# SwiGLU blocks of a hybrid decoder trunk: ten of eleven chunk pairs in a seven-product block scheme, with the norm's factor put on behind the product

**Profiler page.** The page is one execution under the profiler, slowest core; times in us unless marked ns, Lnnn a source line. Parts: engine busy times, 40 slices in busy tenths (PEclk is TensorE's granted clock), DMA queues, the critical chain, the costliest instruction groups (busy, mean ns, idle before and its releaser), DMA issues.

```text
span 1433.1 us, 18980 instructions
## 1 busy us (share of the span) xinstructions
PE 1416.5 (99%) x7282; PEld 1165.9 (81%) x7282; DVE 980.5 (68%) x1289; ACT 699.4 (49%) x1116; POOL 253.3 (18%) x278
## 2 busy tenths in 40 slices
PE   8999999999999999999999999999999999999999
PEld 7878888778888888888888877777788888888887
DVE  4797877875697888433487756779544988887231
ACT  5566666654445446422233357778324455455121
POOL 4324334101200000000100008776203000000000
PEclk9999999999999999999999999999999999999999
DMA  8200010311332332232232233332222432221322
GB/s 334 102 30 31 30 60 2 118 60 66 107 122 91 116 118 88 89 116 90 89 118 88 88 120 119 117 118 89 88 89 88 147 118 104 91 95 64 118 91 86
DMA packets 27461, 139.51 MB, mean 97 GB/s; under 512 B 2672, under 2 KB 3440, under 8 KB 17136
## 3 DMA queue, kind: packets, MB, share of 16 engines
q1 hardware_dynamic: 24640, 127.54, 25.5%
q10 hardware_dynamic: 2736, 10.81, 2.1%
HBM read 136.18 MB, written 2.16 MB: 97 GB/s over the span
## 4 chain that ended last, share of the span: by engine, by line
PE 91%; DVE 3%; ACT 3%; POOL 1%; issue 1%; DMA 0%; SPq 0%; ACTq 0%; DVEq 0%; POOLq 0%
PE ps L631 16%; PE ps L633 16%; PE ps L632 16%; PE ps L789 7%; PE ps L787 7%; PE ps L788 7%; PE ps L1045 5%; PE ps L1229 3%; PE ps L1023 2%; PE ps L1003 2%; PE ps L1281 1%; PE ps L768 1%; PE ps L912 1%; PE ps L947 1%; PE ps L948 1%
## 5 line engine op out<-in xcount | busy, mean ns | idle before, releaser
L1870 DVE TENSOR_TENSOR wl<-wraw,wh 128x2048 fp32r<-128x2048 f32 x77 | 176.6, 2294 | 159.6 <-ACT wh L1326 159.6
L1326 ACT ACTIVATE wh<-wraw 128x2048 fp32r<-128x2048 f32 x77 | 147.1, 1911 | 174.4 <-PE ps L633 172.0
L787 PE MATMUL ps<-wh,mix_hi 128*128 128x512 f32 x448 | 174.4, 389 | 0.0
L789 PE MATMUL ps<-wh,mix_lo 128*128 128x512 f32 x448 | 174.3, 389 | 0.0
L788 PE MATMUL ps<-wl,mix_hi 128*128 128x512 f32 x448 | 174.3, 389 | 0.0
L631 PE MATMUL ps<-xh,wh 128*128 128x512 f32 x384 | 152.4, 397 | 0.0
L633 PE MATMUL ps<-xh,wl 128*128 128x512 f32 x384 | 149.7, 390 | 0.0
L632 PE MATMUL ps<-xl,wh 128*128 128x512 f32 x384 | 149.6, 390 | 0.0
L631 PE MATMUL ps<-hidden_hi,wh 128*128 128x512 f32 x352 | 139.4, 396 | 0.0
L633 PE MATMUL ps<-hidden_hi,wl 128*128 128x512 f32 x352 | 137.1, 390 | 0.0
L632 PE MATMUL ps<-hidden_lo,wh 128*128 128x512 f32 x352 | 137.1, 389 | 0.0
(11 more groups left out here) (354 smaller groups left out, 3048.9 us busy)
## 6 DMA issues: line engine op xcount, KB each, us to landing
wraw<-wstream SPq DMA_DIRECT2D x95, 1024.0 KB, 4.9
wx<-wstream SPq DMA_DIRECT2D x16, 1024.0 KB, 6.8
rowc<-cum_rows ACTq DMA_DIRECT2D x16, 512.0 KB, 3.6
cw<-cw_in SPq DMA_DIRECT2D x1, 4096.0 KB, 14.0
xT<-xT_in SPq DMA_DIRECT2D x8, 256.0 KB, 6.6
part<-xT_in ACTq DMA_DIRECT2D x1, 2048.0 KB, 10.3
out<-xT SPq DMA_DIRECT2D x8, 256.0 KB, 6.4
wraw<-wstream SPq DMA_DIRECT2D x2, 512.0 KB, 8.8
```

The costliest lines, as they stand in the source:

```text
L787: mm(o, x, hi[:, :, w], start=start and k == 0, stop=False, skip_group_check=True)
L789: ins = mm(o, xl_, hi[:, :, w], start=False, stop=k == 3, skip_group_check=True)
L1326: A(wh[:, n % 2, :], wraw[:, n % 2, :], ACT.Copy).then_inc(hi_done, 1)
L1870: TTo(wl[:, s, :], wraw[:, s, :], wh[:, s, :].bitcast(F32), ALU.subtract).then_inc(lo_done, 1)
```

**Starting point.**

- median of 3 runs: 1432.88 us
- profiled execution, its own time: 1434.92 us
- its span: 1433.1 us
- TensorE matmul (PE) busy: 1416.5 us, 99%
- VectorE (DVE) busy: 980.5 us, 68%
- ScalarE (ACT) busy: 699.4 us, 49%
- GpSimd (POOL) busy: 253.3 us, 18%
- chain that ended last, share of PE: 91% (DVE 3%, ACT 3%, POOL 1%, issue 1%)
- granted TensorE clock: 0.999 of full speed

**Reference program.**

```python
def rms_norm(x, w):
    xf = x.astype(jnp.float32)
    xf = xf * lax.rsqrt(jnp.mean(xf * xf, axis=-1, keepdims=True) + EPS)
    return (xf * w.astype(jnp.float32)).astype(x.dtype)

def swiglu(h, w_gate, w_up, w_down):
    return (jax.nn.silu(h @ w_gate) * (h @ w_up)) @ w_down
...
        h = h + mix.astype(h.dtype)
        h = h + swiglu(rms_norm(h, ffn_norm_w[i]), ffn_w_gate[i], ffn_w_up[i], ffn_w_down[i]).astype(h.dtype)
```

**Change tried.** PLAIN falls from 3 to 1 and each SwiGLU block has five units of the block scheme in place of four. The remaining plain pair is computed token-major, gate and up of 128 tokens in one bank (first_pair). xn is gone: the quarter blocks A11, A12 and A22 are read from the split x itself, and only the four sums are split (from xw, x times the norm's weight), partly inside the first unit. The norm's factor is now a scale of each token on ScalarE (gate) and VectorE (up); so its broadcast over partitions by a matmul falls away in the SwiGLU blocks. All 22 tiles of hidden values are transposed, where 16 were; six of them in the last unit, where two were. Cut to its core:

```diff
-PLAIN = 3
+PLAIN = 1
...
-MIXES = KT + 4
-OPERANDS = BLOCKS + PARTS * UNITS
+MIXES = 4
+OPERANDS = PARTS * UNITS
...
-        for n in range(BLOCKS):
+        for n in range(MIXES):
...
+        token_hidden = a.take("token_hidden", [P, FT, TT, P])
         TILE = SEQ * 4
+        xw = nc.alloc_sbuf_tensor_at("xw", [P, KT, SEQ], F32, offset=token_at + (FT - KT) * TILE)
...
+        A11, A21 = half_chunk(xw, 0, 0), half_chunk(xw, 0, 256)
+        A12, A22 = half_chunk(xw, 4, 0), half_chunk(xw, 4, 256)
+
+        def mix_of(i):
+
+            return {S1_AT: 0, S2_AT: 1, S4_AT: 2, S3_AT: 3}[i]
...
+        def x_operand(i, k, tt):
+
+            if i in (A11_AT, A12_AT, A22_AT):
+                kt, t0 = k + (0 if i == A11_AT else 4), (2 * P if i == A22_AT else 0) + tt * P
+                return xh[:, kt, t0:t0 + P], xl[:, kt, t0:t0 + P]
+            t = slice(tt * P, (tt + 1) * P)
+            return mix_hi[mix_of(i)][:, k, t], mix_lo[mix_of(i)][:, k, t]
...
-            def first_chunk(n, L):
-
-                pe.wait_ge(lo_done, n + 1)
-                s = n % 2
+            def first_pair(n0, L, t0):
+
                 for kt in range(KT):
+                    n = n0 + kt // 4
+                    if kt % 4 == 0:
+                        pe.wait_ge(lo_done, n + 1)
                     fresh(L)(kt)
-                    for m in range(2):
-                        w = slice(kt * 256 + m * P, kt * 256 + (m + 1) * P)
-                        ins = split_product(ps[:, 4 + m, :], (wh[:, s, w], wl[:, s, w]), xs(kt), kt == 0, kt == KT - 1)
-                        if kt == KT - 1:
+                    if kt == 6:
+                        pe.wait_ge(evac, t0)
+                        column_sums(L, 3)
+                    w = slice(kt % 4 * 256, (kt % 4 + 1) * 256)
+                    hi, lo = by_gate(wh[:, n % 2, :])[:, :, w], by_gate(wl[:, n % 2, :])[:, :, w]
+                    for tt in range(TT):
+                        if kt == 0 and tt == 3 and L == 1:
+                            pe.wait_ge(part_done, KT)
+                        t, o = slice(tt * P, (tt + 1) * P), by_gate(ps[:, 4 + tt, :])
+                        mm(o, xh[:, kt, t], hi, start=kt == 0, stop=False)
+                        mm(o, xh[:, kt, t], lo, start=False, stop=False)
+                        ins = mm(o, xl[:, kt, t], hi, start=False, stop=kt == KT - 1)
+                        if kt % 4 == 3 and tt % 2:
                             ins.then_inc(products, 1)

...
-            def column_sums(L):
+            def column_sums(L, bank=7):

                 pe.wait_ge(acc_done, 8 * (L + 1))
                 for tt in range(TT):
-                    ins = mm(ps[:, 7, tt:tt + 1], sqacc[:, tt * P:(tt + 1) * P], tri[:, 2, 0:1], start=True, stop=True)
+                    ins = mm(ps[:, bank, tt:tt + 1], sqacc[:, tt * P:(tt + 1) * P], tri[:, 2, 0:1], start=True, stop=True)
                 ins.then_inc(colsum_done, 1)
...
             def turn_hidden(f, t):
...
-                    ins = pe.transpose(ps[:, TURN_BANKS[n % 4], tt * P:(tt + 1) * P], token_hidden[:, tt, n * P:(n + 1) * P],
-                                       ident[:, :])
+                    ins = pe.transpose(ps[:, turn_bank(t), tt * P:(tt + 1) * P], token_hidden[:, t, tt, :], ident[:, :])
                 ins.then_inc(hidden_turned, 1)
...
                 def product(i, bank, start):
+                    if u == 0 and i in (S1_AT, S2_AT, S3_AT, S4_AT):
+                        pe.wait_ge(mix_lo_done, MIXES * f + mix_of(i) + 1)
                     for h in range(2):
                         pe.wait_ge(part_lo, operand(f, u, 2 * i + h) + 1)
...
-                                x, xl_ = mix_hi[i][:, k, t], mix_lo[i][:, k, t]
+                                x, xl_ = x_operand(i, k, tt)
                                 mm(o, x, hi[:, :, w], start=start and k == 0, stop=False, skip_group_check=True)
...
                         ins.then_inc(part_mm, 1)
+
+                def turn_two(t):
+                    if u == UNITS - 1:
+                        turn_hidden(f, t)
+                        turn_hidden(f, t + 1)
...
                     pe.wait_ge(h_done, 4 * (U - 1) + 1)
+                else:
+                    pe.wait_ge(mean_done, 3 * f + 2 - f)
                 product(S1_AT, z_bank, True)
                 if u:
                     pe.wait_ge(unit_added, 3 * U)
                 else:
-                    pe.wait_ge(gate_in, h0 + 2 * PLAIN)
+                    pe.wait_ge(evac, t0 + 2)
                 product(S2_AT, y_bank, True)
                 pe.wait_ge(unit_copied, 3 * U + 1)
+                turn_two(0)
                 product(A12_AT, x_bank, False)
                 pe.wait_ge(unit_copied, 3 * U + 3)
+                turn_two(2)
                 product(S3_AT, y_bank, False)
+                turn_two(4)
                 product(S4_AT, z_bank, False)
                 pe.wait_ge(unit_added, 3 * U + 2)
-                if u == UNITS - 1:
-                    turn_hidden(f, 2 * PLAIN)
-                    turn_hidden(f, 2 * PLAIN + 1)
                 product(A22_AT, y_bank, False)

             def ffn(up, down, L):
-                n0, t0, h0, f = CHUNK[up], EVAC[up], 2 * PLAIN * (L == 3), int(L == 3)
...
-                first_chunk(n0, L)
-                chunk_F(n0 + 1, None, 0, xs, range(KT), (2, 3), True, True, before=first_up)
-                chunk_F(n0 + 2, None, 0, xs, range(KT), (0, 1), True, True, inside=sums)
-                chunk_F(n0 + 3, None, 0, xs, range(KT), (2, 3), True, True, before=lambda m: pe.wait_ge(evac, t0 + 1 + m))
-                turn(2)
+                n0, t0, f = CHUNK[up], EVAC[up], int(L == 3)
+                first_pair(n0, L, t0)
                 for u in range(UNITS):
-                    pair_unit(f, n0, u, h0)
+                    pair_unit(f, n0, u)
...
-                    if (m == 0 and 4 <= kt < 10) or (m == 1 and kt < 8):
-                        turn_hidden(f, 2 * PLAIN + (kt - 2 if m == 0 and kt < 8 else kt + 6))
+                    t = {(0, 0): 6, (0, 1): 7, (0, 3): 8, (0, 5): 9, (0, 7): 10, (0, 8): 19, (0, 10): 20, (0, 12): 21}.get(
+                        (m, kt), kt + 11 if m == 1 and kt < 8 else None)
+                    if t is not None:
+                        turn_hidden(f, t)
+                pe.wait_ge(hl_done, FT * f + FIRST_TURNED)
                 residual(down, hs, each=lambda kt: pe.wait_ge(hl_done, FT * f + kt + 1), inside=turns)
...
+            def mix(f, n):
+
+                act.wait_ge(mix_done, MIXES * f + n + 1)
+                A(mix_hi[n][:, :, :], mix_raw[n][:, :, :], ACT.Copy).then_inc(mix_hi_done, 1)
+
+            def first_gates(f, L, n0):
+
+                act.wait_ge(rstd_done, L + 1)
+                act.wait_ge(products, 2 * (n0 + 2))
+                for tt in range(TT):
+                    A(gate_tile(tt // 2, tt % 2), ps[:, 4 + tt, 0:256], ACT.Silu, scale=rstd_of(tt)).then_inc(act_done, 1)

...
-                A(dst, src, ACT.Silu).then_inc(act_done, 1)
-
-            def pair_unit(f, n0, u):
+                for tt in range(2):
+                    gate = gates_of(src, tt)
+                    ins = A(gate if j is None else gate_tile(j, tt), gate, ACT.Silu, scale=rstd_of(2 * tokens + tt))
+                ins.then_inc(act_done, 1)
...
                 pair_hi(f, n0, u, 3)
                 if u:
                     pair_act(f, u - 1, 3)
+                else:
+                    first_gates(f, L, n0)
+                    act.wait_ge(acc_done, 8 * (L + 1))
...
                 pair_hi(f, n0, u, 5)
+                if not u:
+                    mix(f, 2)
+                    mix(f, 3)
                 pair_hi(f, n0, u, 6)
...
+                if last:
+                    hidden_hi_tile(f, 0)
+                    hidden_hi_tile(f, 1)
                 pair_hi(f, n0, u, 10)
+                pair_hi(f, n0, u, 11)
+                if last:
+                    hidden_hi_tile(f, 2)
+                    hidden_hi_tile(f, 3)
...
+            def ffn(up, down, L):
+                n0, t0, f = CHUNK[up], EVAC[up], int(L == 3)
+                split_hi(n0 + 1)
+                square(0, L, None, 0, LATE[L])
+                square(1, L, None, 0, LATE[L])
+                act.wait_ge(evac, t0)
+                for t in range(KT):
+                    A(xw[:, t, :], xT[:, t, :], ACT.Copy, scale=col(NORMCOL[L] + t)).then_inc(x_scaled, 1)
+                    if t < KT - 2:
+                        square(t + 2, L, None, 0, LATE[L])
+                for h in range(2):
+                    pair_hi(f, n0, 0, h)
+                mix(f, 0)
+                mix(f, 1)
+                for u in range(UNITS):
+                    pair_unit(f, n0, u, L)
+
...
+            def mix_sum(f, n):
+
+                s1, s2, s4, s3 = (t[:, :, :] for t in mix_raw)
+                dst, one, two, op = ((s1, A21, A22, ALU.subtract), (s2, s1, A11, ALU.subtract), (s4, s2, A12, ALU.add),
```

(259 more changed lines are left out.)

92 lines of the change are left out of this document (33 added, 59 removed).

**Estimate beforehand.** TensorE was taken to bound both SwiGLU blocks. Per block -3.5 us of saved work, +3 and +5 us of waits gave +4.5, +9 for two: 1441 us, taken as 1440, range 1429 to 1446.

**Effect.** New time over old: 1.0098, so slower.

The changed kernel takes 1446.7 us (median of 4 runs, 1446.18 to 1448.41) where the kernel before takes 1432.53 us beside it: ratio 1.0098, 95% interval 1.0085 to 1.0111, or 14.2 us more. The profiled executions differ a little less, 1445.2 against 1433.1 us of span; the profiled run of before was itself 2.4 us over its median. So the two traces show 12.1 us of the 14.2.

What follows compares the result with a forecast made beforehand.

Steps and rivals of the forecast that it cites:

- The saving, by count: Per SwiGLU block: 24 fewer matmuls save 5.4 us, the broadcast about 0.8, six tiles of transposes cost 2.7; net -3.5 us.
- Two waits in the first unit, 3 + 5 us: Per block: TensorE waits 3 us for the column sums, then 4 us for VectorE before S3 plus 1 us small waits.
- The wait for the column sums: First pair: sums come 72 matmuls in, at 364.2, but GpSimd ends its additions at 367.2; 3 us.
- the second wait: First unit: VectorE reaches the low part for S3 at 400, TensorE wants S3 at 395 to 396; 4 us more.
- the 1 us of small waits before S3: First unit: TensorE has small waits, 1 us per block, before its wait for VectorE at S3.
- After the first unit VectorE fits again, 31.5 us in 38: Units after the first: VectorE has 31.5 us of work in 38, after the first unit's waits.
- The way to the other side: Mixes and sums keep pace, additions end sooner relative to TensorE, only counted matmuls and transposes remain: 1426 us; faster by over 0.2%: 0.22.

**Why the prediction was right in direction and half the size.**

Forecast were 1440 us, 7.1 more than before, within 1429 to 1446; measured were 1446.7 us, 14.2 more.

**The main cause, as measured.** The seven-product unit that replaces two plain pairs saves matmuls, but the two pairs were also the time in which VectorE formed the operands of the first unit. Without them VectorE starts on these operands at 366.70 us, 19.3 us into the block, has 27 operations of about 1.14 us and some small ones in a row, and ends the one that S3 (the unit's fifth product) needs at 399.20; S3 starts 51.94 us after its block (52.40 in the second one), where its matmuls alone would put it at 44.3. That is 7.6 and 8.1 us per block. With the column sums moved behind the first pair, S3's operand moved ahead of work that can wait, and three quarters of each mix left out, S3 came at 45.2 us and the kernel took 1431.1 us, 15.6 less than the changed kernel and level with the one before but for 0.1%; the two moves alone gave 7.4 of that. The late start belongs to the cause by the same timelines: VectorE stood idle for 11.1 us before 366.70, because ScalarE rounded the unit's first weights only behind the squares and scaled copies. No run moved this start, so what an earlier one would give is open.

**The saving, by count: right.** Forecast were 24 matmuls fewer and no broadcast, six tiles of transposes more, net 3.5 us less per block. The run with the mixes thinned, which has nearly none of the first unit's waits, bears the direction out: it was 1.7 us faster than the kernel before (95% interval of the ratio 0.9979 to 0.9998). Of the 7 us it kept no more, because S3 was still 0.8 to 0.9 us late per block and the end of each block cost 1.7 us more than was forecast (below).

**Two waits in the first unit, 3 + 5 us: right in sum, but one loss and not two.** The wait for the column sums was forecast at 3 us and came as 2.81 and 2.76; VectorE was forecast to be through with the low part for S3 at 400, and was at 399.2. The prediction wrote them as two terms. They are one loss: S3's start is set by VectorE, and what TensorE loses ahead of it is taken off the wait there. With the column sums moved behind the first pair, the kernel took 1447.8 us, no less, and S3 stayed at 52 us; with the order of VectorE changed alone it took 1441.7 us, and with both 1439.3. The total of 8 us per block held, against 7.6 and 8.1, because the forecast reckoned the second wait with TensorE already delayed by the first. How it is shared out did not hold: the 1 us of small waits before S3 did not come, and slow matmuls stood in its place (next point).

**The clock: not forecast, and mostly without effect here.** After the wait for the column sums the granted clock was 0.60 of full speed, averaged over 4 us, in the first block and 0.50 for 6 us in the second, and before the wait 1.00; matmuls started 0.43 us apart. That is 2 and 3.5 us more in the first pair. The wait before S3 was shorter for it (2.67 and 1.56 us where 4 were forecast), so it cost next to nothing beyond VectorE's chain; S3 was 0.46 us later in the second block. The Trainium skill (TensorE: Matmul & The Clock Gate, section "Wait — 56ns, not 53.3ns?") gives 426.7 ns from start to start for 512 columns at 1.2 GHz; the trace agrees, with 0.42 to 0.43 us.

**"After the first unit VectorE fits again, 31.5 us in 38": the step that failed.** It holds nearly for the middle units (32.06 us of work in 38), but the prediction stopped there and priced the last unit and the down product by the count of transposes alone, 0.45 us a tile. Both took more. The down product grew by 1.97 us in place of 0.9 for two more tiles, since TensorE stands idle 0.70 us for the low part of hidden tile 6, which VectorE makes only behind a weight split:

```profile
577.45 0.40 PE L664 MATMUL ps<-hidden_hi,wl 128*128 128x512 f32 x1
578.54 0.51 PE L662 MATMUL ps<-hidden_hi,wh 128*128 128x512 f32 x1 [0.70 <-DVE hidden_lo L1984]
```

```profile
575.59 2.29 DVE L1915 TENSOR_TENSOR wl<-wraw,wh 128x2048 fp32r<-128x2048 f32 x1 [0.79 <-ACT wh L1364]
577.80 2.48 DVE L1984 TENSOR_TENSOR hidden_lo<-ps,hidden_hi 128x512 fp32r<-128x512 f32 x4
```

The last unit grew from 38.97 to 41.42 us, 2.45 in place of 1.8 for four more tiles; 0.18 us of that is idle time before the third of its six, and most of the rest lies in longer steps around that tile. Together that is 1.7 us per block that no term of the forecast held, where the trace has +6.01 and +6.45 in place of +4.5. What holds tile 6 up is read from these rows; no run moved it.

Of the 6.7 us between 1440 and 1446.7 these two ends thus are 3.4. Another 1.9 is rounding: 1432.88 + 9 is 1441.9, which was written as 1441 and then taken as 1440. The rest, 1.4, goes with the distance between the two traces (12.1 us) and the medians (14.2), which no row places; its cause stays open. The upper end of the range, 1446, fell 0.7 us short.

**The way to the other side** (mixes and sums keep pace: 1426 us) did not come; where the mixes were thinned until they nearly kept pace, 1431.1 us remained.

**What to carry to other kernels.**

When work is taken from the engine that bounds a stage, ask what the other engines did under its cover: here each plain pair was 21.8 us of cover for VectorE's preparation, and the first unit could not start its fifth product sooner than VectorE's list allowed. Waits ahead of one fixed arrival do not add: find the last arrival (how long after the start of the stage does this instruction start, in each variant?), and shorten what leads to it, first by putting what is needed later behind it, which alone gave 5 us here. Price the end of the stage too, not only its start.

**What the runs showed of the hardware that was not expected.**

A gap of under 3 us can halve TensorE's clock, but does not always. In the changed kernel, and in its variants with the column sums moved, with VectorE's order changed and with both, eight idle gaps of 2.75 to 2.86 us were followed by matmuls 0.42 to 0.43 us apart; one of 2.84 us (both moves, first block) and one of 2.67 us (the changed kernel, before S3) were not. Four of the eight ended with the column sums, eight matmuls of one column each, so that wide matmuls paused there for 3.7 us or more; the other four were plain gaps. Where one plain gap of 2.84 us left the clock alone, the variant with the column sums moved has a gap of the same length at the same place, and there it fell. Busy time of the engines in the stretch behind two gaps of the variant with both moves, of 2.84 and 2.76 us, and behind that gap of the variant with the column sums moved:

```profile
377.80:380.80 3.00, 2.98 (x13) 2.52 (x14) 3.00 (x3) 3.00 (x7) 0.00 (x0) 1.00 0.00 0
1114.70:1118.70 4.00, 3.98 (x10) 3.13 (x11) 4.00 (x6) 4.00 (x8) 0.00 (x0) 0.50 0.01 2
```

```profile
377.80:380.80 3.00, 2.96 (x7) 2.44 (x8) 3.00 (x3) 3.00 (x7) 0.00 (x0) 0.51 0.00 0
```

The third number from the end is the granted clock: 1.00 (2.4 GHz), 0.50 (1.2 GHz) and 0.51. One fall cost 1.5 to 3.5 us, from half of the gap to a little more than the gap itself. What decides between the two was not tried.
